# Fetching the next expert's token rows with a gathering DMA instead of products with a choice matrix

### What is the reference?

```python
def _swiglu(h, w_gate, w_up, w_down):
    return (jax.nn.silu(h @ w_gate) * (h @ w_up)) @ w_down

def _moe_swiglu(h, router, w_gate, w_up, w_down):
    logits = (h @ router).astype(jnp.float32)
    top_vals, top_idx = lax.top_k(logits, TOP_K)
    gates = jax.nn.softmax(top_vals, axis=-1)
    combine = jnp.sum(jax.nn.one_hot(top_idx, N_EXPERTS, dtype=jnp.float32) * gates[..., None], axis=-2)
    y = jnp.zeros(h.shape, jnp.float32)
    for e in range(N_EXPERTS):
        y = y + combine[..., e:e + 1] * _swiglu(h, w_gate[e], w_up[e], w_down[e]).astype(jnp.float32)
    return y.astype(h.dtype)
```

### What was edited?

The rows `XN` are written once to device memory (`expert_rows`, 1 MB) by a DMA of GpSimd. For the next expert a product of `sel` with the token numbers gives each slot its token (`slot_token`); GpSimd then fetches 128 rows of 4 KB with one indirect DMA into one half of `XN`, and TensorE transposes them (8 transposes of 128 x 128) after step (2,8). The first expert is still gathered by products. The order of the two uses of the spare banks is swapped: `USE_SEL` is now 5 and `USE_X` is 6. `selT`, gates and token numbers are made after step (2,1); ScalarE and VectorE take them at their step (2,3), and take the gathered rows at (2,10) and (2,11). Slots without a token fetch row 0 and have gate 0.

```diff
+    rows = nc.dram_tensor("expert_rows", (SEQ, D), F32, kind="Internal").ap()
...
-        USE_Y, USE_X, USE_SEL, USE_LAST_Y = 2, 5, 6, 9
+        USE_Y, USE_SEL, USE_X, USE_LAST_Y = 2, 5, 6, 9
...
-            def gather(nxt, banks):
+            def gather_first(banks):
...
                 for t in range(T):
-                    last = nc.tensor.matmul(ps[:, 0:2], sel[:, t, :], combine[:, t, :, bass.ds(nxt, 1)],
+                    nc.tensor.matmul(ps[:, 0:2], sel[:, t, :], combine[:, t, :, bass.ds(nxt, 1)],
+                                     start=(t == 0), stop=(t == T - 1))
+                for t in range(T):
+                    last = nc.tensor.matmul(ps[:, 2:3], sel[:, t, :], consts[:, C_TOK + t:C_TOK + t + 1],
                                             start=(t == 0), stop=(t == T - 1))
...
-                coming = gather(i + 1, lambda key: claim_spare({"x": key[-1], "selT": 0, "gate": 1}[key[0]],
-                                                               USE_X if key[0] == "x" else USE_SEL))
+                def gathered_T():
+
+                    pe.wait_ge(sem("rows_gathered"), 16 * (i + 1))
+                    for h in range(2):
+                        ps = claim_spare(h, USE_X)
+                        for k in range(4):
+                            kk = P * (4 * h + k)
+                            last = nc.tensor.transpose(ps[:, P * k:P * k + P], XN[:, (i + 1) % 2, kk:kk + P], ident)
+                        last.then_inc(sem(f"spare_full{h}"), 1)
+
+                coming = choose(i + 1, lambda key: claim_spare({"selT": 0, "gate": 1}[key[0]], USE_SEL))
...
-                    if g == 2 and s == 3:
+                    if g == 2 and s == 1:
                         pe.wait_ge(sem("sel_ready"), i + 2)
                         for b in range(2):
                             next(coming)[1].then_inc(sem(f"spare_full{b}"), 1)
-                    if g == 2 and s == 6:
-                        for b in range(2):
-                            next(coming)[1].then_inc(sem(f"spare_full{b}"), 1)
+                    if g == 2 and s == 8:
+                        gathered_T()
...
+            pool.wait_ge(sem("xg_ready"), 2)
+            nc.gpsimd.dma_start(rows.rearrange("(t p) n -> p t n", p=P), XN[:, :, :]).then_inc(sem("rows_stored"), 16)
+            pool.wait_ge(sem("rows_stored"), 16)
+
+            def items(p):
+                for i in range(NE * p, NE * p + NE):
+                    pool.wait_ge(sem("slot_token_ready"), i + 1)
+                    nc.gpsimd.indirect_dma_start(XN[:, (i + 1) % 2, :], None, rows,
+                                                 bass.IndirectOffsetOnAxis(ap=slot_token[:, 0:1], axis=0))\
+                        .then_inc(sem("rows_gathered"), 16)
+            passes(pool, items)
...
-                    if (g, s) == (2, 5):
+                    if (g, s) == (2, 10):
                         for h in range(2):
                             ps = there(h, USE_X)
...
-                    if (g, s) == (2, 8):
+                    if (g, s) == (2, 3):
                         ps = there(0, USE_SEL)
...
-                    if (g, s) == (2, 6):
+                    if (g, s) == (2, 11):
                         for h in range(2):
                             dve.wait_ge(sem("xe_high"), i * 2 + (h + 3))
...
-                    if (g, s) == (2, 9):
+                    if (g, s) == (2, 3):
                         dve.wait_ge(*spare_full(1, i, USE_SEL))
+                        nc.vector.tensor_copy(slot_token, spare[1][:, 2:3]).then_inc(sem("slot_token_ready"), 1)
```

More of the change, by code:

```diff
@@ L57 @@
 CROSS = SQ + 2
-C_ID, C_PERM, C_MA, C_MB, C_RST, C_FREQ, C_TRI, C_ONE, C_SLOT, C_IOTA, C_END = np.cumsum(
-    [0, P, P, 3 * P, 3 * P, SEQ, 1, P, P, P, NE]).tolist()
+C_ID, C_PERM, C_MA, C_MB, C_RST, C_FREQ, C_TRI, C_ONE, C_SLOT, C_IOTA, C_TOK, C_END = np.cumsum(
+    [0, P, P, 3 * P, 3 * P, SEQ, 1, P, P, P, NE, T]).tolist()
 def shape_constants():
@@ L88, in shape_constants @@
     c[:, C_IOTA:C_IOTA + NE] = np.arange(NE)[None, :]
+    for t in range(T):
+        c[:, C_TOK + t] = P * t + np.arange(P)
     onehot = np.zeros((NHB, NHB, SEQ), np.float32)
@@ L280, in trunk @@
         SS, MS, RS, WARM = 0, 2, 4, 6
+        slot_token = small[:, 126:127].bitcast(U32)
         MX, SM, RI = 8, 40, 72
@@ L915, in gather, with choose @@
                     yield ("x", h), last
+                yield from choose(0, banks)
+            def choose(nxt, banks):
                 ps = banks(("selT",))
@@ L923, in gather @@
                 for t in range(T):
-                    last = nc.tensor.matmul(ps[:, 0:2], sel[:, t, :], combine[:, t, :, bass.ds(nxt, 1)],
+                    nc.tensor.matmul(ps[:, 0:2], sel[:, t, :], combine[:, t, :, bass.ds(nxt, 1)],
+                                     start=(t == 0), stop=(t == T - 1))
+                for t in range(T):
+                    last = nc.tensor.matmul(ps[:, 2:3], sel[:, t, :], consts[:, C_TOK + t:C_TOK + t + 1],
                                             start=(t == 0), stop=(t == T - 1))
                 yield ("gate",), last
-            pe.wait_ge(sem("xg_ready"), 1)
+            pe.wait_ge(sem("xg_ready"), 2)
             pe.wait_ge(sem("sel_ready"), 1)
-            for key, last in gather(0, lambda key: claim(("first",) + key, side)[0]):
+            for key, last in gather_first(lambda key: claim(("first",) + key, side)[0]):
                 last.then_inc(bank_full(work.where[("first",) + key][0]), 1)
```

### What did one profiled run look like?

How to read it: one execution, slowest core, us unless ns; L and a number is a source line. 1 busy time by engine, 2 the same in 40 slices (tenths; PEclk the granted TensorE clock), 3 DMA queues, 4 the chain that set the end, 5 groups by cost and what they waited for, 6 DMA issues and landing times. The chain is left out here.

```text
span 1531.4 us, 18645 instructions
## 1 busy us (share of the span) xinstructions
PE 1476.2 (96%) x7651; PEld 1236.3 (81%) x7651; DVE 1176.6 (77%) x1072; ACT 979.3 (64%) x852; POOL 8.0 (1%) x12
## 2 busy tenths in 40 slices
PE   4988999999999899999999999999999999999996
PEld 4876788888988788888888888888888888888885
DVE  4566454545766798898989889889889888988984
ACT  4445444445355586776777777677677677767763
POOL 1000000000000000000000000000000000000000
PEclk9999999999999999999999999999999999999998
DMA  9342265554444399999999999999999999999990
GB/s 318 111 138 83 88 220 193 184 187 152 141 149 152 125 404 362 359 371 356 341 373 361 335 368 368 341 363 358 347 359 364 359 343 367 362 333 380 355 343 31
DMA packets 149438, 430.46 MB, mean 281 GB/s; under 512 B 9897, under 2 KB 32730, under 8 KB 149338
## 3 DMA queue, kind: packets, MB, share of 16 engines
q1 hardware_dynamic: 146560, 427.33, 77.5%
q10 hardware_dynamic: 2786, 1.87, 0.5%
HBM read 428.11 MB, written 1.05 MB: 280 GB/s over the span
## 5 line engine op out<-in xcount | busy, mean ns | idle before, releaser
L1915 DVE TENSOR_TENSOR hi_lo_e<-raw,hi_lo_e 128x2048 fp32r<-128x2048 f32 x168 | 383.1, 2290 | 93.4 <-ACT hi_lo_e L1402 92.5
L1915 DVE TENSOR_TENSOR hi_lo<-raw,hi_lo 128x2048 fp32r<-128x2048 f32 x168 | 381.3, 2287 | 27.8 <-ACT hi_lo L1402 27.7
L1402 ACT ACTIVATE hi_lo_e<-raw 128x2048 fp32r<-128x2048 f32 x168 | 321.9, 1918 | 115.8 <-PE work L528 67.6
L1402 ACT ACTIVATE hi_lo<-raw 128x2048 fp32r<-128x2048 f32 x168 | 321.8, 1918 | 95.1 <-PE work L528 62.8
L526 PE MATMUL work<-hi_lo,xt 128*128 128x512 f32 x776 | 307.9, 397 | 1.4 <-ACT A L1196 1.0
L528 PE MATMUL work<-hi_lo,xt 128*128 128x512 f32 x776 | 302.8, 390 | 0.0
L527 PE MATMUL work<-hi_lo,xt 128*128 128x512 f32 x776 | 302.5, 390 | 0.0
L344 DVE TENSOR_TENSOR hi_lo<-raw,hi_lo 128x2048 fp32r<-128x2048 f32 x69 | 157.7, 2290 | 114.0 <-ACT hi_lo L338 114.0
L338 ACT ACTIVATE hi_lo<-raw 128x2048 fp32r<-128x2048 f32 x69 | 131.5, 1911 | 83.2 <-PE acc L528 46.9
L526 PEld LDWEIGHTS work<-hi_lo,xt 128*128 128x128 f32 x776 | 145.8, 188 | 31.0 <-ACT A L1196 1.4
L528 PEld LDWEIGHTS work<-hi_lo,xt 128*128 128x128 f32 x776 | 145.6, 188 | 30.8
(11 more groups left out here) (287 smaller groups left out, 1829.9 us busy)
## 6 DMA issues: line engine op xcount, KB each, us to landing
raw<-in_w_gate_moe SPq DMA_DIRECT2D x112, 1024.0 KB, 7.1
raw<-in_w_up_moe SPq DMA_DIRECT2D x112, 1024.0 KB, 7.1
raw<-in_w_down_moe SPq DMA_DIRECT2D x112, 1024.0 KB, 7.3
raw<-in_w_in_c SPq DMA_DIRECT2D x32, 512.0 KB, 4.7
raw<-in_w_in_ab SPq DMA_DIRECT2D x24, 512.0 KB, 8.9
raw<-in_w_gate_ffn SPq DMA_DIRECT2D x22, 512.0 KB, 4.0
raw<-in_w_up_ffn SPq DMA_DIRECT2D x22, 512.0 KB, 5.1
raw<-in_w_down_ffn SPq DMA_DIRECT2D x22, 512.0 KB, 4.4
```

The costliest lines, as they stand in the source:

```text
L1402: nc.scalar.activation(ring_slot(c)[0], raw[:, raw_slot(c), :], ACT.Copy).then_inc(sem("split_hi"), 1)
L1915: nc.vector.tensor_tensor(low_, raw[:, raw_slot(c), :], high_.bitcast(F32), ALU.subtract).then_inc(sem("split_lo"), 1)
```

### How long did it take before?

| | |
|---|---|
| median of three runs | 1534.1 us |
| the profiled execution, its own time | 1533.21 us |
| its span, first to last instruction | 1531.4 us |
| TensorE (PE) busy | 1476.2 us, 96% |
| VectorE (DVE) busy | 1176.6 us, 77% |
| ScalarE (ACT) busy | 979.3 us, 64% |
| GpSimd (POOL) busy | 8.0 us, 1% |
| mean granted clock of TensorE | 0.991 |
| DMA | 430.46 MB, mean 281 GB/s |

### What was expected?

TensorE was taken to set the time from 560 us on. Work and wait, 7.9 us, plus the clock, 12.8, made 20.7 on 1533.2, 1553.9; with 0.9 for the median, 1554.8 us, range 1538 to 1565.

### Did it help?

Change in run time: +1.4%.

The changed kernel takes 1555.72 us in the median of four runs (1554.52 to 1556.1), the kernel before 1534.09 (1534.0 to 1534.88). The ratio is 1.0139, with a 95% interval of 1.0123 to 1.0155: slower by 21.6 us. The forecast was 1554.8, in a range of 1538 to 1565.

The account below looks back on a forecast made before the run.

Parts of the forecast that it names:

- What goes and comes on TensorE: Per expert, 4.44 us of products and choice go, 0.88 of transposes come; without a wait 2.4 us saved, 19 in all.
- The wait: After step (2,1) TensorE waits for `hidden_low` to free the banks, the second 3.4 us later; step (2,2) 4.49 us late.
- The clock: TensorE's clock halves for 3.4 us around the gap in most of eight experts: 1.6 us each, 12.8 us.
- The token numbers: Two more one-column products beside the gates after step (2,1), four passes: 0.44 us, and 0.44 once in the first gather.
- The gather: GpSimd's fetch of the next expert's rows takes 10 us of the 17.6 available before step (2,8) ends, so is hidden.
- the other estimate for it: The Trainium skill's fit for a GpSimd DMA, 2.0 us plus bytes over 436 GB/s: 3.2 us for the gather, also hidden.
- The weights: Weight chunks are loaded some 12.1 us ahead; 9.8 us at most plus 1.4 for a gather still fits.
- The rival that ended on the other side: `hidden_low` done by the time TensorE asks after step (2,1), no wait: 19 us less, 1515 us; chance 0.09.
- The rival in which the clock doesn't fall: The wait after step (2,1) arises but TensorE's clock stays up: 7.9 us slower, 1542 us; chance 0.18.

Follow-up runs that it names:

- e1: The changed kernel with VectorE's `hidden_low` of strip 1 one step earlier, ahead of one low part instead of behind it: 1515.24 us, ratio 0.988.
- e3: The changed kernel with twelve unused products of 512 columns on TensorE behind step (2,1), where it waits for the banks: 1542.1 us, ratio 1.0053.
- e6: e1 with the token numbers as a third column of the gates' table, one pair of products instead of two: 1511.14 us, ratio 0.985.
- e5: e1 without GpSimd's store and gathers and TensorE's wait for the rows, so experts 1 to 7 work on wrong rows: 1515.23 us.
- e2: The kernel before with only the two uses of the spare banks swapped, no GpSimd DMA, token numbers or transposes: 1580.74 us, ratio 1.0301.
- e7: The changed kernel with `selT`, gates and token numbers after step (2,3) again and the gathered rows' transposes after step (2,7): 1524.91 us, ratio 0.9946.

### Why was the prediction right?

The sum, term by term. It can be read in the period of an expert, which is free of what happens ahead of the experts. *What goes and comes on TensorE* was forecast at 19 us less without a wait; e1, where no wait arises, is 19.3 us below the kernel before. Its period is 121.29 us, 2.4 below, as worked out. *The wait* was 3.4 us for the second bank; TensorE's step (2,2) starts 4.41 us late where 4.49 was forecast, and e3 less e1, the same clock with and without the wait, is 26.9 us or 3.36 an expert (3.38 in the periods, 124.67 against 121.29; the forecast's share is 4.49 less the 1.14 that the choice takes without a wait, 3.35). *The clock* was 1.6 an expert, 12.8 us; the periods of e3 and the changed kernel differ by 1.62, their medians by 13.6 us. That the three measured terms, -19.3 + 26.9 + 13.6 = 21.2, come near the 21.6 measured proves nothing, as they are differences along one chain from the kernel before over e1 and e3 to the changed one; what bears the forecast out is each term beside its own forecast.

*The token numbers* were 0.44 us; 0.45 in the trace (722.73 to 723.18), and e6 shortens the period by 0.44 with them. *The gather* was taken at 10 us and landed in 7.1 in the median; the other estimate for it, 3.2 us, was less than half of that. Its room was given as 17.6 us, where 737.2 - 719.4 is 17.8, and came to 19.2 (724.75 to 743.96) with the low clock in it. *The weights* still come in time: no wait of ScalarE for `raw` arose, and e5 puts the cost of the gathers in an expert at zero.

The rival that ended on the other side (no wait, 1515 us) named its own condition: the release 3.4 us earlier. e1 meets it (`hidden_low` ends at 711.40, 2.97 behind the start of TensorE's transposes at 708.43, where it was 717.09 - 710.04 = 7.05 before) and gives 1515.24. The rival in which the clock doesn't fall gave 1542; e3 is that one and gives 1542.1.

One term was right in part by luck. A low stretch had two lengths, 3.4 and 6.8 us, and I took the short one on the ground that dense products follow the gap at once. The changed kernel shows the short one eight times. But e2 has the same gap with almost the same work behind it (four thin passes in place of eight) and shows the long one seven times, so that ground does not decide it. The short one goes with a fall that comes after the dense products have begun, here and in e2's first expert, the long one with a fall within the gap; why the fall came where it did is not shown. With the long one the sum would have come out some 10 us too small, as that of e2 did by 9. The mean granted clock was to be 0.97 and is 0.98, with the low stretches as forecast. That the sum came within 0.9 us of the median is closer than its terms allow: this one execution was 1.95 us late before it reached the experts.

### What carries over to other kernels?

When a use of a shared buffer moves earlier, look up who releases it and when that release falls in its engine's own order; a slack of 2 us two steps later was a delay of more than 3 us here. The cure may be on the releasing engine and free: an instruction moved into time in which that engine waits. And a gap on a TensorE that is otherwise full should be priced at more than its length, since the clock can fall behind it: 1.6 us for a gap of 2.8 here, nothing for gaps of 0.6 to 1.4 in e7.

### What did the runs show of the hardware?

Behind a gap of 2.83 us, with two transposes and the thin passes after it, TensorE's clock was halved in all eight experts of the changed kernel and of e2; behind the gaps of e7, 0.6 to 1.4 us, in none of eight. The fall came after or within the gap. The low stretch was 3.4 us where it began after the dense products had started (723.80 against 723.18; 596.21 against 595.03, e2) and 6.8 us where it began 0.1 to 0.4 us ahead of the transposes (852.2 against 852.49 in e2's third expert).

A gather of 128 rows of 4 KB by GpSimd's indirect DMA lands in 6.4 to 7.6 us while the weight stream runs (7.1 in the median; 7.2 to 8.2 and 7.7 in e7, 9.1 at most in e1), beside 7.2 for 1 MB of weights. GpSimd itself is busy with it for 0.94 us.
